# Depthwise convolution on TensorE as 32x32 tiles in eight parts, in place of 64x64 tiles in four units

### What does this kernel compute?

```python
def causal_dwconv(x, w, b):
    k, c = w.shape
    y = lax.conv_general_dilated(
        x, w[:, None, :].astype(x.dtype), window_strides=(1,), padding=[(k - 1, 0)],
        dimension_numbers=("NWC", "WIO", "NWC"), feature_group_count=c)
    return y + b.astype(x.dtype)

def reference(x, p, ...):
    for i in range(DEPTH):
        h = rmsnorm(x, g_mix[i])
        zq, zf, zi, zog, zglu, zga, zgb = jnp.split(h @ w_in[i], SPLITS, axis=-1)
        # mixer A: HGRN2 gated linear recurrence over q, f, i, og, then y_a = o @ w_br_a[i]
        ...
        # mixer B: Conformer convolution module
        u = zglu + b_glu[i]
        u = u[..., :CONV_WIDTH] * jax.nn.sigmoid(u[..., CONV_WIDTH:])
        u = causal_dwconv(u, conv_w[i], conv_b[i])
        u = jax.nn.silu(layernorm(u, ln_g[i], ln_b[i]))
        y_b = u @ w_br_b[i]
        y = jax.nn.sigmoid(zga) * y_a + jax.nn.sigmoid(zgb) * y_b
        x = x + y @ w_out[i]
        # gated MLP with a causal convolution of 3, then the per-layer input embedding
        ...
    return rmsnorm(x, g_final)
```

### What was edited?

TR becomes 32, so NT is 4: sixteen 32x32 tiles, 576 matmuls of 256 columns per pass where there were 288, and regrouping copies of 32 partitions, four DMAs out and four in per quarter. The convolution is cut into eight parts (five or four of the nine shifts each) between gate groups; two quarters share four banks. The order of gate groups, banks and some VectorE and ScalarE steps changes with it, and the statistics come after the first gate group of chunk 3. The functions that issue the copies and build the taps are unchanged in text and go by NT and TR.

```diff
--- before.py
+++ after.py
@@ -26,7 +26,7 @@
 ARENA = 80000
 LN63 = 63 * math.log(2.0)
 NSLOT = 5
-TR = 64
+TR = 32
 NT = 128 // TR
 TC = TR // 4
 
@@ -78,15 +78,16 @@
          "late": [[], [], [0, 1], [2, 3, 4], [5, 6, 7], [8, 9, 10], [11, 12, 13], [14, 15]]}
 VCHUNK = [[], [], [0], [1], [2], [3], [4, 5], [6, 7]]
 VACT = range(5)
-GFIRST = (0, 1, 2, 3, 0, 1, 2, 3, 5, 4)
+GBANKS = (0, 1, 2, 3, 0, 1, 2, 3, 0, 1, 2, 3, 5, 4, 0, 1, 2, 3, 6, 7, 0, 1, 4, 5, 6, 7, 0, 1, 5, 2, 3, 4)
+CONVGATE = [("g", 0, "f"), ("c", 0, 0), ("g", 0, "q"), ("c", 0, 1), ("g", 0, "og"), ("c", 1, 0), ("g", 1, "f"), ("c", 1, 1),
+            ("g", 1, "q"), ("g", 1, "og"), ("c", 2, 0), ("g", 2, "f"), ("c", 2, 1), ("g", 2, "q"), ("c", 3, 0), ("g", 2, "og"), ("c", 3, 1),
+            ("g", 2, 0), ("g", 3, "f"), ("stat",), ("g", 3, "q"), ("g", 3, "og"), ("g", 3, 1)]
+
+
 def gate_banks():
 
-    out, n = {}, 0
-    for i in range(8):
-        for nm in ["f", "q", "og"] + VCHUNK[i]:
-            out[i, nm] = GFIRST[n] if n < 10 else (0, 1, 5, 2, 3, 4, 6, 7)[(n - 10) % 8]
-            n += 1
-    return out
+    keys = [(i, nm) for i in range(8) for nm in ["f", "q", "og"] + VCHUNK[i]]
+    return dict(zip(keys, GBANKS))
 
 
 def rec_order():
@@ -119,7 +120,6 @@
 LAYER += [("ffn", ("wd", cb, kh), 2816) for cb in range(4) for kh in range(2)]
 LAYER += [("ple", ("pg", 0), 4096), ("ple", ("pp",), 2048), ("ple", ("pg", 1), 4096)]
 GBANK = gate_banks()
-CONVGATE = [("g", 0, "f"), ("c", 0), ("g", 0, "q"), ("c", 1), ("g", 0, "og"), ("g", 1, "f"), ("c", 2), ("g", 1, "q"), ("c", 3), ("g", 1, "og")]
 ORDER = rec_order()
 FBANK = {k: 5 + (i + 1) % 3 for i, k in enumerate(k for k in ORDER if k[0] in ("gb", "brb"))}
 BRANCH = [("bra", 0), ("bra", 1)]
@@ -235,7 +235,7 @@
         hsm = hsm_sb[:, :].rearrange("p (h c x) -> p h c x", h=4, x=2)
         emc3, elc3 = hsm[:, :, :, 0], hsm[:, :, :, 1]
         sgt = [A(i * 2048, 512, F32) for i in range(2)]
-        TAPS = [24576 + m * 1152 if m < 8 else 39936 + (m - 8) * 1152 for m in range(16)]
+        TAPS = [39936 + m * 576 for m in range(16)]
         tap = [A(TAPS[m], 9 * TR).rearrange("p (k c) -> p k c", k=9) for m in range(16)]
         u = [A(61440 + cc * 2048, T).rearrange("p (q f) -> p q f", q=4) for cc in range(4)]
         u4 = ar[:, 61440 // 2:61440 // 2 + 4096].rearrange("p (c q f) -> p c q f", c=4, q=4)
@@ -363,7 +363,9 @@
             return (i + st[2]) % 3
 
         def glu_bank(st, cc, i):
-            return (cc * 4 + i + (2 if st == (1, "mix", 0) else 0)) % 6
+            if st == (1, "mix", 0) and cc < 2:
+                return (cc * 4 + i + 4) % 6
+            return i if cc > 2 or st == (1, "mix", 0) else (cc * 4 + i) % 6
 
         def dst_of(st):
             return hp if st[1] == "ple" and st[2] == 1 else hh
@@ -504,24 +506,26 @@
                     emptied[b] = free, (st, cc, t)
                     w_used[key] = s_, (st, cc, t)
 
-        def pe_conv(e, st, w):
-
-            banks = [4 + w % 2 * 2 + i for i in range(NT)]
-            e.wait_ge(s_halo.h, s_halo.at((st, "in", w)))
-            e.wait_ge(s_fold[w].h, s_fold[w].at((st, NT - 1)))
-            e.wait_ge(s_tap.h, s_tap.at((st, w)))
-            for k in banks:
-                e.wait_ge(*last(k))
-            for b in (2 * w, 2 * w + 1):
-                for L in range(9):
-                    for i in range(NT):
-                        for j in range(NT):
-                            m, ri, rj = b * NT + j, slice(i * TR, (i + 1) * TR), slice(j * TR, (j + 1) * TR)
-                            ins = e.matmul(bank(banks[i])[rj, b % 2 * 256:b % 2 * 256 + 256], tap[m][ri, L, :], uf[ri, m, 8 - L:264 - L],
-                                           start=L == 0, stop=L == 8)
-            ins.then_inc(s_conv.h, s_conv.tick((st, w)))
-            for k in banks:
-                emptied[k] = s_z32, (st, w)
+        def pe_conv(e, st, b, part):
+
+            h = b // 2
+            if b % 2 == 0 and part == 0:
+                e.wait_ge(s_halo.h, s_halo.at((st, "in", 2 * h + 1)))
+                for i in range(NT):
+                    e.wait_ge(*last(4 + i))
+            if part == 0:
+                e.wait_ge(s_fold[b].h, s_fold[b].at((st, NT - 1)))
+                e.wait_ge(s_tap.h, s_tap.at((st, b)))
+            for L in (range(5), range(5, 9))[part]:
+                for i in range(NT):
+                    for j in range(NT):
+                        m, ri, rj = b * NT + j, slice(i * TR, (i + 1) * TR), slice(j * TR, (j + 1) * TR)
+                        ins = e.matmul(bank(4 + i)[rj, b % 2 * 256:b % 2 * 256 + 256], tap[m][ri, L, :], uf[ri, m, 8 - L:264 - L],
+                                       start=L == 0, stop=L == 8)
+            if b % 2 and part:
+                ins.then_inc(s_conv.h, s_conv.tick((st, h)))
+                for i in range(NT):
+                    emptied[4 + i] = s_z32, (st, 2 * h + i // 2)
 
         def pe_stat(e, st):
 
@@ -596,12 +600,11 @@
             for what, *a in CONVGATE:
                 if what == "g":
                     pe_gate(e, st, *a)
+                elif what == "c":
+                    pe_conv(e, st, *a)
                 else:
-                    pe_conv(e, st, *a)
-            for nm in ["f", "q", "og"] + VCHUNK[2]:
-                pe_gate(e, st, 2, nm)
-            pe_stat(e, st)
-            for n in range(3, 8):
+                    pe_stat(e, st)
+            for n in range(4, 8):
                 for nm in ["f", "q", "og"] + VCHUNK[n]:
                     pe_gate(e, st, n, nm)
             for what, *a in ORDER:
@@ -933,24 +936,24 @@
                     act_root(e, before(st))
             act_gate1(e, st, 0)
             act_log(e, st, 0)
+            act_decay(e, st, 0)
             act_zsq(e, st, 0)
-            act_decay(e, st, 0)
             act_zsq(e, st, 1)
             act_gate1(e, st, 1)
+            act_gate1(e, st, 2)
             act_zsq(e, st, 2)
             act_zsq(e, st, 3)
-            act_gate1(e, st, 2)
             e.wait_ge(s_lnm.h, s_lnm.at(st))
             e.activation(out=mt, in_=bank(7)[:, 0:256], func=AF.Identity, scale=1.0 / 512).then_inc(s_mt.h, s_mt.tick(st))
             act_log(e, st, 1)
             act_log(e, st, 2)
             act_values(e, st, 0)
             act_decay(e, st, 1)
+            act_decay(e, st, 2)
             e.wait_ge(s_var.h, s_var.at(st))
             e.activation(out=vt, in_=vt, func=AF.Ln, bias=EPS).then_inc(s_vln.h, s_vln.tick(st))
             e.wait_ge(s_vln.h, s_vln.at(st))
             e.activation(out=vt, in_=vt, func=AF.Exp, scale=-0.5).then_inc(s_vt2.h, s_vt2.tick(st))
-            act_decay(e, st, 2)
             for n in (3, 5):
                 act_gate1(e, st, n)
                 act_lnorm(e, st, n - 3)
@@ -1343,28 +1346,28 @@
             if hf == 0:
                 dve_halo(e, st, 0)
             dve_z(e, st, 0)
-            dve_zb(e, st, 0)
             dve_z(e, st, 1)
-            dve_zb(e, st, 1)
             dve_half(e, st, 0)
             dve_decay(e, st, 0)
+            dve_zb(e, st, 0)
+            dve_zb(e, st, 1)
+            dve_gate1(e, st, 1)
             if hf == 0:
                 dve_halo(e, st, 1)
-            dve_gate1(e, st, 1)
+            dve_gate1(e, st, 2)
             for i in (2, 3):
                 dve_z(e, st, i)
             for i in (2, 3):
                 dve_zb(e, st, i)
-            dve_gate1(e, st, 2)
             dve_prod(e, st, 1)
             dve_prod(e, st, 2)
+            dve_decay(e, st, 1)
             e.wait_ge(s_mt.h, s_mt.at(st))
             e.wait_ge(s_lnq.h, s_lnq.at(st))
             e.tensor_tensor(out=vt, in0=mt, in1=mt, op=ALU.mult).then_inc(s_mt2.h, s_mt2.tick(st))
             e.wait_ge(s_mt2.h, s_mt2.at(st))
             e.scalar_tensor_tensor(out=vt, in0=bank(6)[:, 0:256], scalar=1.0 / 512, in1=vt, op0=ALU.mult, op1=ALU.subtract).then_inc(
                 s_var.h, s_var.tick(st))
-            dve_decay(e, st, 1)
             dve_decay(e, st, 2)
             for n in (3, 5):
                 dve_lnorm(e, st, n - 3)
```

### What does the profiler show before the change?

One profiled execution on the slowest core, in us unless ns is written; L12 is line 12 of the kernel. 1 busy time (PEld: TensorE's weight loads), 2 busy tenths in 40 slices (PEclk: granted clock), 3 DMA queues, 4 the chain that ended last, 5 costly groups with the idle time before them and its releaser, 6 DMA issues.

```text
span 2053.4 us, 31529 instructions; the slowest of 8 cores (2048.3 to 2053.4 us)
## 1 busy us (share of the span) xinstructions
PE 1967.4 (96%) x10800; PEld 919.5 (45%) x10800; DVE 1387.3 (68%) x1889; ACT 1092.5 (53%) x1328; POOL 113.9 (6%) x182
## 2 busy tenths in 40 slices
PE   5899999999999999999999999999999999999995
PEld 2544445444444444444444444544444444444442
DVE  5586476756997369943867746676679934986376
ACT  2386437643875167722447643576277714774155
POOL 0000000000000000000000000000000000000005
PEclk9999999999999999999999999999999999999997
DMA  9456453544433554354453535453433344435335
GB/s 181 98 121 132 73 98 73 103 75 93 83 56 57 93 103 72 53 89 97 86 109 78 88 72 96 91 103 63 93 72 72 61 84 93 83 56 97 76 71 164
DMA packets 63041, 182.63 MB, mean 89 GB/s; under 512 B 5372, under 2 KB 30760, under 8 KB 51112
## 3 DMA queue, kind: packets, MB, share of 16 engines
q0 software_dynamic: 23408, 140.89, 39.3%
q1 hardware_dynamic: 39480, 39.72, 6.9%
HBM read 304.65 MB, written 16.82 MB: 157 GB/s over the span
## 4 chain that ended last, share of the span: by engine, by line
PE 84%; DMA 5%; DVE 4%; ACT 3%; issue 2%; SPq 1%; DVEq 0%; ACTq 0%; POOLq 0%
PE ps L670 30%; PE ps L377 24%; PE ps L690 15%; PE ps L641 5%; PE ps L502 3%; DMA scr_u<-arena 3%; PE ps L718 2%; PE ps L520 1%; ACT L881 1%; DVE arena L1105 1%; DVE arena L1458 1%; PE ps L761 1%; DVE x_sb L1461 1%; PE ps L409 1%; DMA x_sb<-xT 1%
## 5 line engine op out<-in xcount | busy, mean ns | idle before, releaser
L670 PE MATMUL ps<-h_sb,ws_sb 128*128 128x512 bf16 x2816 | 609.1, 379 | 0.0
L1443 DVE SCALAR_TENSOR_TENSOR arena<-arena,cv_sb 128x1024 f32<-128x1024 bf16 x352 | 433.2, 1281 | 40.2 <-ACT arena L1021 38.1
L670 PEld LDWEIGHTS ps<-h_sb,ws_sb 128*128 128x128 bf16 x2816 | 275.2, 98 | 332.1 <-issue 1.2
L377 PE MATMUL ps<-h_sb,ws_sb 128*128 128x512 bf16 x1792 | 412.3, 382 | 8.8 <-DVE arena L1332 8.8
L690 PE MATMUL ps<-arena,ws_sb 128*128 128x512 bf16 x1408 | 305.2, 379 | 0.0
L792 ACT ACTIVATE arena<-x_sb 128x1024 bf16<-128x1024 f32 x88 | 92.9, 1056 | 362.5 <-DVE x_sb L1450 257.4
L377 PEld LDWEIGHTS ps<-h_sb,ws_sb 128*128 128x128 bf16 x1792 | 172.2, 98 | 211.9 <-issue 19.7
L1016 ACT ACTIVATE arena<-ps 128x1024 bf16<-128x1024 f32 x176 | 180.3, 1024 | 119.2 <-PE ps L670 115.5
L1021 ACT ACTIVATE arena<-ps,cv_sb 128x1024 f32<-128x1024 f32 x176 | 211.8, 1203 | 9.2 <-DVE arena L1419 9.2
L690 PEld LDWEIGHTS ps<-arena,ws_sb 128*128 128x128 bf16 x1408 | 137.4, 98 | 166.1 <-issue 0.8
L1523 POOL DMA_DIRECT2D ws_sb<-wpk x152 | 80.7, 534 | 1827.3 <-PE ps L377 654.9
(11 more groups left out here) (148 smaller groups left out, 1857.6 us busy)
## 6 DMA issues: line engine op xcount, KB each, us to landing
ws_sb<-wpk POOLq DMA_DIRECT2D x92, 1024.0 KB, 10.4
ws_sb<-wpk POOLq DMA_DIRECT2D x32, 704.0 KB, 7.7
ws_sb<-wpk POOLq DMA_DIRECT2D x16, 768.0 KB, 9.1
x_sb<-xT SPq DMA_DIRECT2D x32, 256.0 KB, 11.0
outT<-arena SPq DMA_DIRECT2D x32, 256.0 KB, 3.3
ws_sb<-wpk POOLq DMA_DIRECT2D x12, 512.0 KB, 7.3
arena<-scr_rs SPq DMA_DIRECT2D x11, 512.0 KB, 3.6
scr_u<-arena SPq DMA_DIRECT2D x32, 128.0 KB, 4.1
```

The costliest lines, as they stand in the source:

```text
L377: ins = e.matmul(out, w_, r_, start=i == 0, stop=i == len(pairs) - 1)
L670: ins = e.matmul(bank(2 * p + t), wv[:, kc, hs(ji)], hh[kc][t], start=kc == 0, stop=kc == 7)
L1443: e.scalar_tensor_tensor(out=ac, in0=z[:, k:k + T], scalar=cvc(l, C_FW + (gv * 22 + j) * 3 + k), in1=ac, op0=ALU.mult, op1=ALU.add).then_i ...
```

### How fast was the old version?

| | before |
| --- | --- |
| time, median of 3 runs | 2059.11 us (2058.05 to 2171.98) |
| profiled execution | 2054.93 us, span 2053.4 us on its slowest core |
| TensorE matmuls busy | 1967.4 us, 96% of the span |
| VectorE busy | 1387.3 us, 68% |
| ScalarE busy | 1092.5 us, 53% |
| chain that ended last | TensorE 84%, DMA 5%, VectorE 4%, ScalarE 3% |
| granted TensorE clock, mean by core | 0.986 to 0.991 |

### What happened to the run time?

Slower: a run takes 1.1% more time than it did.

The changed kernel takes 2082.62 us, median, where the kernel before took 2058.58 us beside it: 1.0113 times as long, 95% interval 1.0096 to 1.0129, about 23 us. The profiled execution took 2081.96 us, with a span of 2080.4 us on core 1, its slowest. Disturbed runs are left out of the ratios and of all comparisons, but not of these two medians, which leaves two runs of one experiment and one of another, without an interval.

The account below looks back on a forecast made before the run. The prediction took TensorE to set the pace where the change acts. From 2059 us it took off 5 for faster convolution and added 4 for stalls: about 2058 us, 8 in 10 between 2044 and 2074.

Parts of the forecast that it names:

- an even pace of the matmuls: Convolution on TensorE: weight loads and instruction issue would not keep 6.7 ns per matmul; 7 to 13 ns per pair estimated.
- The gain of the tiles: Convolution matmuls on TensorE: 8.4 us per pass becomes 5.5 to 9.1, 1.3 saved as the middle, 5 us in four passes.
- the 0.2 us per part that it set for the drain: Convolution on TensorE: each of eight parts drains for 0.2 us, making 3.9 us per pass into 5.5.
- The way to the loss by issue rate: Convolution on TensorE: pairs no faster than 23 ns, a pass 14.8 us, kernel 2089 us; slower by over 2% given 0.03.
- stalls of 4 us in all: Convolution waiting for regrouped input: 1 us of new stall on each pass, more on the first, 4 us in all.
- The addition itself: SyncE queue: eight DMAs per regrouping instead of four, about 0.6 us each, so about 2.4 us more per regrouping.
- the absorption: TensorE order: more gate groups ahead of later units absorb most of the 2.4 us per regrouping, leaving 1 us per pass.

### Why was the prediction wrong?

The prediction said 2058 us, 2044 to 2074, no change; the kernel took 2082.6 us, 23 us more than before. The main cause is the lateness of the regrouped convolution input: with 32x32 tiles SyncE issues eight DMAs per quarter of the channels instead of four, and TensorE waits for what they bring. Splitting those DMAs alone, in the old kernel with its 64x64 tiles and old order, cost 18.7 us (2078.2 against 2059.5); bringing a quarter back in one DMA in the changed kernel brought it to about 2070 us. A second cause is that TensorE runs out of instructions and stops; the prediction had the supply of instructions only as an even pace of the matmuls.

- **The gain of the tiles was right.** It expected 7 to 13 ns per 32x32 matmul and 1.3 us less per pass. Measured were 11.8 and 12.0 ns with the drain, about 9 without the 0.2 us per part that it set for the drain: unbroken, 6.8 us per pass after 8.4, 1.6 us less, 6 us in all. (Its own figures give 5.6 to 9.1 us per pass and 1.1 us saved in the middle, where it wrote 5.5 and 1.3; that is small beside the miss.)
- **The way to the loss by issue rate did not happen.** It feared pairs no closer than 23 ns, and 2089 us. The time came near that, but not on that way: unbroken parts run at 12 ns.
- **The term that failed first: stalls of 4 us in all.** The step was that more gate groups ahead of the later units absorb most of the 2.4 us added per regrouping, so that 1 us of new stall stays on each pass, more on the first. The addition itself was right (5.3 us of issue per quarter on average after 2.8), the absorption was not: the four quarters go through one queue, so the additions pile up. They do so most in the first pass, for which the prediction set no figure: there the last return was issued 24.4 to 26.1 us after the first gate group on all eight cores, where before it was 14.6 to 19.4, and the convolution waited 11.7 to 14.8 us for its input, where it waited 3.9 to 7.8. In the fourth pass, the one that the prediction read, only three of eight cores still wait (3.6 to 5.3 us); on the slowest the last transfer ran there beside a weight load that a finished gate group had released, and took 9.8 us. Over all passes the wait rose from 8.9 to 20.1 us on that core, 11.2 us of new stall against the 4 us of the sum. How much of it is issue time and how much the meeting with weight loads was not separated.
- **What each wait costs afterwards was left out.** Behind a wait of 9.08 us the granted clock was 0.50, the 1.2 GHz level, and eight gate matmuls took 3.59 us instead of 1.90. Unchanged gate matmuls ran 13.3 us longer in all on that core (423.8 and 61.0 after 412.3 and 59.2).
- **The breaks were missing.** Parts of the convolution stop in the middle with nothing to wait for in the profile, at the same instructions on all eight cores: in the fourth pass behind the 55th matmul of the third part, and then behind the 49th of the sixth or the 15th of the eighth, which lie 126 pairs of weight load and matmul apart. On the slowest core they come to 5.7 us in the changed kernel, and to 12.3 us when a quarter comes back in one DMA, where the input is no later than before (that the late input hid a part of them is argued from this, not shown). That they follow the number of instructions is shown: issuing each matmul of the old kernel as two of half the columns gave 13.3 to 17.4 us of breaks, and computing five of the nine shifts with 32x32 tiles left none.
- **What a break waits for is instructions.** Each of 121 breaks of over 0.4 us (in the changed kernel, in it with one return DMA, and in the old one with halved matmuls) ended 1.2 to 1.6 us after a 16 KB packet of the instruction queue did, and that queue moved nine packets more for 2304 more instructions of TensorE, 256 to a packet (126 pairs are 252, and some waits). By the Trainium skill, "Runtime: NRT & Kernel Launch", section on instruction fetch mechanics, engines refill their instructions by DMA in blocks of 256, and the cost of crossing a block is mostly hidden. The trace agrees with the blocks, and not with the second half here: one break took 2.15 us in the changed kernel. A weight load beside the fetch is not needed for a break: in the old kernel with halved matmuls one of 3.07 us came while the DMA engines moved a single packet of instructions. Whether weight loads make the long ones longer was not tried.
- **A small one:** a gate group now waits 1.1 us per pass for ScalarE, 4.5 us in all, read from the trace and still there where a quarter comes back in one DMA. The change reorders gate groups, banks and ScalarE's work; which of these it is, was not tried.

The costs do not add up plainly: the DMAs alone cost 18.7 us, the change with one return DMA about 10 us, and the whole change 23 us. The smaller sum is in line with breaks that partly fall into time in which TensorE waits anyway.

### What carries over to other kernels?

Smaller tiles on TensorE may multiply more than matmuls: here the DMAs that lay out the input follow the tile count, and a queue that issues them at about 0.6 us each is part of the price. Lay out the scratch tensor so that one DMA serves all tiles, and read the lateness where the chain of dependent transfers ends, not per transfer, and in every pass, not only in one. Count also the instructions per microsecond: matmuls at 12 ns with their weight loads ran out of instructions, and neither that wait nor the low clock behind the longer ones can be seen in the columns of the work.

### What was not expected of the hardware?

TensorE can stop for lack of instructions without any semaphore: in the old kernel with each matmul split in two, single breaks reached 5.8 us, and 13.3 to 17.4 us in all per core. Such breaks show in the waits as "issue" in the middle of a run of like matmuls, and a packet on the instruction queue ends 1.2 to 1.6 us before TensorE goes on. And sixteen 32x32 tiles of 256 columns ran at 12 ns per matmul, drain included, 2.4 times as dense as the 29 ns of four 64x64 tiles, where four times as many tiles were in use.
